# Route and Experts as one stage, the first modulation row spread by TensorE, and the first four experts fetched without waits between them

## What was changed

There are three parts. `Modulation` of layer 0 no longer goes through DRAM for its own row: TensorE multiplies a broadcast identity column with the row tile (4 matmuls of 128x128 by 128x512), and ScalarE and VectorE copy the result into `bc`. The other row still goes through DRAM, and `NormIn`'s SyncE waits for its store at tile 1. `Experts` is no longer a stage: each engine's part of `Route` calls it at its end, after waits on the semaphores that it needs. And the wait for a shared tile before each of the first four expert fetches is gone.

```diff
@@ -116,6 +116,8 @@
 
         eng.drain().then_inc(self.stage_done, 1)
         eng.wait_ge(self.stage_done, 5 * n)
+        if n % 2 == 0:
+            eng.drain()
 
 
 def wait_some(eng, sem, value):
@@ -282,11 +284,11 @@
 
     PAIRS = KT // 2
     COLS = 4 * BANK
-    BIAS_AT, GAIN_AT, ROW_AT = 6 * KT * P, 6 * KT * P + BANK, 6 * KT * P + 2 * BANK
+    BIAS_AT, GAIN_AT, ROW_AT = 6 * KT * P, 6 * KT * P + BANK, 19 * BANK
 
     def __init__(self, m, layer, norm):
         super().__init__(m)
-        self.product, self.rows, self.biased, self.ready, self.stored = self.signals("mod", "product rows biased ready stored")
+        self.product, self.rows, self.biased, self.ready, self.spread = self.signals("mod", "product rows biased ready spread")
         self.layer, self.norm = layer, norm
         self.pair = [self.own(f"weights_part{i}") for i in range(self.PAIRS)]
 
@@ -315,9 +317,10 @@
         m, L = self.m, self.layer
         act.wait_ge(self.ready, 1)
         for s in range(4):
-            act.dma_start(m.modrow[L, :, s * BANK:(s + 1) * BANK],
-                          self.bank_row(self.ROW_AT)[32 * s:32 * s + 2, :]).then_inc(self.stored, 16)
-        act.wait_ge(self.stored, 64)
+            act.dma_start(m.modrow[L, 1:2, s * BANK:(s + 1) * BANK],
+                          self.bank_row(self.ROW_AT)[32 * s + 1:32 * s + 2, :]).then_inc(self.norm.mods, 16)
+        act.wait_ge(self.spread, 1)
+        self.nc.scalar.copy(m.bc[:, 0:D], m.ps[:, 3 * BANK:5 * BANK])
 
     def pe(self, pe):
         m, te = self.m, self.nc.tensor
@@ -327,6 +330,13 @@
                 last = te.matmul(m.ps[32 * s:32 * s + 32, 0:BANK], m.cond[:, k, :],
                                  self.chunk(k)[:, s * BANK:(s + 1) * BANK], start=(k == 0), stop=(k == KT - 1))
         last.then_inc(self.product, 1)
+
+        pe.wait_ge(self.ready, 1)
+        for pair in ((2, 3), (0, 1)):
+            for s in pair:
+                last = te.matmul(m.bank(1 + s), m.ident[:, 32 * s:32 * s + 1].broadcast_to([P, P]),
+                                 self.bank_row(self.ROW_AT), start=True, stop=True)
+            last.then_inc(self.spread, 1)
 
     def dve(self, dve):
         m, v = self.m, self.nc.vector
@@ -338,6 +348,8 @@
         half = slice(2 * 32, 4 * 32)
         v.scalar_tensor_tensor(row[half, :], row[half, :], 1.0, self.bank_row(self.GAIN_AT)[half, :],
                                ALU.add, ALU.mult).then_inc(self.ready, 1)
+        dve.wait_ge(self.spread, 2)
+        v.tensor_copy(m.bc[:, D:2 * D], m.ps[:, BANK:3 * BANK])
 
 
 class NormIn(Stage):
@@ -418,6 +430,8 @@
             if L or t >= 2:
                 self.load_tile(sp, t)
             if t == 1:
+                if L == 0:
+                    sp.wait_ge(self.mods, 64)
                 self.load_rows(sp, 1, self.mods_ctx)
             if L and t >= 1:
                 self.store_x(sp, t - 1)
@@ -450,7 +464,8 @@
 
     def act(self, act):
         m, a = self.m, self.nc.scalar
-        self.load_rows(act, 0, self.mods)
+        if self.layer:
+            self.load_rows(act, 0, self.mods)
         for t in range(NT + 2):
             if t < NT:
                 x = m.st[:, (t % 2) * D:(t % 2 + 1) * D]
@@ -484,7 +499,8 @@
 
     def dve(self, dve):
         m, v = self.m, self.nc.vector
-        dve.wait_ge(self.mods, 16 * (3 if self.layer else 2))
+        if self.layer:
+            dve.wait_ge(self.mods, 48)
         for t in range(NT + 1):
             if self.side:
                 for q in range(1, 3):
@@ -1515,6 +1531,7 @@
         self.ys = [self.own(f"tile_move{i}") for i in range(2)]
         self.scattered = m.sem(f"route_scattered_{layer}")
         self.layer, self.n, self.experts = layer, tiles, experts
+        self.mine += experts.mine
 
     def gt(self, at, n):
         return self.m.gt[:, at:at + n]
@@ -1537,15 +1554,13 @@
         sp.dma_start(m.regs[0:1, 0:4 * P], m.block_expert.rearrange("c b -> (c b)").unsqueeze(0)).then_inc(self.regs_in, 16)
         sp.wait_ge(self.regs_in, 16)
         for r in range(EARLY):
-            sp.wait_ge(self.y_sb, n - 6 + r)
             expert = self.experts.expert(sp, r)
             self.experts.load_gate_up(sp, expert, r)
             self.experts.load_down(sp, expert, r)
         sp.wait_ge(self.scattered, 16 * n * TOPK)
         sp.dma_start(m.slots[:, :, :].rearrange("p b c -> p (b c)"), self.table_rows()).then_inc(self.table, 16)
-        for i in range(2):
-            sp.wait_ge(self.ys[i], 8 * n)
-        sp.wait_ge(self.table, 16)
+        sp.wait_ge(self.down, n)
+        self.experts.sync(sp)
 
     def multiply(self, engine, t):
 
@@ -1571,6 +1586,7 @@
             g.indirect_dma_start(out=m.slot_table, out_offset=bass.IndirectOffsetOnAxis(
                 ap=self.gt(self.DK + i, 1).bitcast(I32), axis=0), in_=ent[:, i, :], in_offset=None).then_inc(self.scattered, 16)
         self.experts.first_rows(pool)
+        self.experts.pool(pool)
 
     def h_tile(self, t):
         return lambda k: self.m.ht[:, k * TOK + t * P:k * TOK + (t + 1) * P]
@@ -1606,6 +1622,8 @@
                 self.ranks(pe)
         turn_h(n - 1)
         down(n - 1)
+        pe.wait_ge(self.regs_in, 16)
+        self.experts.pe(pe, self.y_sb, n)
 
     def ranks(self, pe):
 
@@ -1650,6 +1668,7 @@
         act.wait_ge(self.regs_in, 16)
         self.experts.hold(act, 0, 0)
         y_out(n - 1)
+        self.experts.act(act)
 
     def dve(self, dve):
         m, v, n = self.m, self.nc.vector, self.n
@@ -1706,7 +1725,10 @@
             self.multiply(v, t).then_inc(self.h_made, 1)
         dve.wait_ge(self.table, 16)
         self.experts.first_lists(dve)
-
+        dve.wait_ge(self.regs_in, 16)
+        for i in range(2):
+            dve.wait_ge(self.ys[i], 8 * n)
+        self.experts.dve(dve)
 
     def pass_tables(self, dve, pad, pend, filled, incl):
 
@@ -1942,7 +1964,7 @@
             pool.wait_ge(self.xl[parity], ((final + (5 - parity)) // 2) * 64)
         settle(pool, self.pool_settled)
 
-    def pe(self, pe):
+    def pe(self, pe, banks_read, count):
         m, te = self.m, self.nc.tensor
 
         def two_units(out, lhs, first, second, start, stop):
@@ -1974,7 +1996,9 @@
         pe.sem_inc(self.down)
 
         def body(b, parity, first):
-            if not first:
+            if first:
+                pe.wait_ge(banks_read, count)
+            else:
                 turn_h(b - 1)
             rank = self.rank(pe, 0, b)
             pe.wait_ge(self.held_gu, 2 * b + 1)
@@ -2169,9 +2193,9 @@
         experts = [Experts(m, 0, NT, norm[1]), Experts(m, 1, LT, output)]
         out = [MixOut(m, 0, NT), MixOut(m, 1, LT)]
         stages = [Setup(m), Modulation(m, 0, norm[0]), norm[0], EvenProjections(m), Fourier(m, out[0]), out[0],
-                  Route(m, 0, NT, experts[0]), experts[0],
+                  Route(m, 0, NT, experts[0]),
                   norm[1], OddProjections(m), Attention(m, out[1]), out[1],
-                  Route(m, 1, LT, experts[1]), experts[1], output][:upto]
+                  Route(m, 1, LT, experts[1]), output][:upto]
         block = ctx.enter_context(nc.Block())
 
         @block.sync
```

## The program it belongs to

```python
def modulate(h, shift, scale):
    return h * (1 + scale) + shift
...
for l in range(DEPTH):                      # DEPTH = 2, D_MODEL = 1024
    sh1, sc1, gt1, sh2, sc2, gt2 = modulation(c, ada_w[l], ada_b[l])     # silu(c) @ w + b, in six parts
    h = modulate(rms_norm(x, norm1_g[l]), sh1, sc1)                      # x: 1024 tokens; ctx: 256 more
    ...
    y = even_mixer(h, ...)                                               # layer 1: odd_mixer
    x = x + gt1 * y
    h2 = modulate(rms_norm(x, norm2_g[l]), sh2, sc2)
    x = x + gt2 * moe(h2, ...)

def moe(xf, router_w, router_b, w1, w3, w2, sw1, sw3, sw2):
    scores = jax.nn.sigmoid((xf @ router_w).astype(jnp.float32))
    _, idx = lax.top_k(scores + router_b, TOP_K)                         # 6 of 64 experts
    g = jnp.take_along_axis(scores, idx, axis=-1)
    g = g / (jnp.sum(g, axis=-1, keepdims=True) + 1e-20) * ROUTED_SCALE
    return routed_experts(xf, idx, g, w1, w3, w2) + swiglu(xf, sw1, sw3, sw2)
```

## Where the time went without the edit

| | before |
|---|---|
| time, median of 3 | 3126.18 us |
| profiled execution, its own time | 3126.06 us |
| its span | 3124.3 us |
| granted TensorE clock, mean | 0.959 |
| TensorE (PE) busy | 2837.9 us (91%) |
| VectorE (DVE) busy | 1118.1 us (36%) |
| ScalarE (ACT) busy | 1184.6 us (38%) |
| GpSimd (POOL) busy | 976.4 us (31%) |
| DMA, mean over the span | 227 GB/s |

### One profiled run, no edit

The page is one execution under the profiler, slowest core; times in us unless marked ns, Lnnn a source line. Parts: engine busy times, 40 slices in busy tenths (PEclk is TensorE's granted clock), DMA queues, the critical chain, the costliest instruction groups (busy, mean ns, idle before and its releaser), DMA issues. The chain is left out here.

```text
span 3124.3 us, 44477 instructions
## 1 busy us (share of the span) xinstructions
PE 2837.9 (91%) x12367; PEld 1229.0 (39%) x12368; DVE 1118.1 (36%) x1820; ACT 1184.6 (38%) x1332; POOL 976.4 (31%) x951
## 2 busy tenths in 40 slices
PE   3999989987999999999958998889889999999995
PEld 1445544443333333333315544445433333333332
DVE  1311215532333333333326633745612333333332
ACT  1211002212555555555532102742125555555550
POOL 1100010045455555445520000100065555545550
PEclk7999999998999999999988999999899999999997
DMA  8430356416988987999685102013168899999985
GB/s 336 182 142 1 120 199 239 182 64 250 310 288 298 327 318 249 380 366 323 184 289 210 38 1 58 1 62 141 49 223 292 294 363 355 366 382 365 362 310 182
DMA packets 152915, 710.65 MB, mean 227 GB/s; under 512 B 38438, under 2 KB 39746, under 8 KB 96132
## 3 DMA queue, kind: packets, MB, share of 16 engines
q1 hardware_dynamic: 91348, 539.96, 43.7%
q0 software_dynamic: 58160, 157.64, 19.1%
q10 hardware_dynamic: 3328, 12.08, 1.1%
HBM read 623.60 MB, written 121.52 MB: 238 GB/s over the span
## 5 line engine op out<-in xcount | busy, mean ns | idle before, releaser
L1950 PE MATMUL ps<-arena,bc 128*64 x2224 | 987.5, 597 | 41.9 <-issue 29.8
L1951 PE MATMUL ps<-ht,bc 128*64 128x512 f32 x2224 | 987.7, 597 | 0.0
L1909 POOL DMA_INDIRECT bc<-h,kv x580 | 585.5, 1010 | 223.7 <-issue 178.4
L2008 ACT COPY ht<-arena 128x2048 f32 x282 | 521.9, 1897 | 155.2 <-issue 89.8
L1950 PE MATMUL ps<-arena,st 128*64 x1112 | 511.7, 604 | 26.6 <-issue 18.9
L1950 PEld LDWEIGHTS ps<-arena,bc 128*64 128x64 f32 x2224 | 295.7, 138 | 604.3 <-issue 601.7
L1951 PE MATMUL ps<-ht,st 128*64 128x512 f32 x1112 | 511.7, 604 | 0.0
L1951 PEld LDWEIGHTS ps<-ht,bc 128*64 128x64 f32 x2224 | 295.7, 138 | 0.0
L2039 DVE STREAM_TRANSPOSE bc<-bc 128x1024 f32<-128x1024 f32 x141 | 290.2, 2058 | 10.4 <-DMA bc<-h,kv 9.1
L1950 PEld LDWEIGHTS ps<-arena,st 128*64 128x64 f32 x1112 | 154.6, 140 | 348.1 <-issue 348.1
L2022 ACT COPY ht<-arena 128x2048 f32 x139 | 264.2, 1901 | 42.7 <-DMA arena<-exp_w_down 37.8
(11 more groups left out here) (255 smaller groups left out, 2981.7 us busy)
## 6 DMA issues: line engine op xcount, KB each, us to landing
arena<-exp_w_gate SPq DMA_DIRECT2D x128, 1024.0 KB, 9.3
arena<-exp_w_up SPq DMA_DIRECT2D x128, 1024.0 KB, 15.9
arena<-exp_w_down SPq DMA_DIRECT2D x128, 1024.0 KB, 17.0
arena<-ada_w POOLq DMA_DIRECT2D x40, 1024.0 KB, 8.0
xres<-st SPq DMA_DIRECT2D x28, 512.0 KB, 3.5
arena<-y SPq DMA_DIRECT2D x28, 512.0 KB, 4.8
y<-gt SPq DMA_DIRECT2D x20, 512.0 KB, 5.9
bc<-h,kv POOLq DMA_INDIRECT x580
```

What stands on the lines that cost most here:

```text
L1909: g.indirect_dma_start(out=self.rows(parity)[:, c * 256:(c + 1) * 256], out_offset=None, in_=h2, in_offset=bass.IndirectOffsetOnAxis(ap=m. ...
L1950: te.matmul(out[0:UNIT], lhs[:, 0:UNIT], first, start=start, stop=stop)
L1951: return te.matmul(out[UNIT:P], lhs[:, UNIT:P], second, start=start, stop=stop)
L2008: a.copy(held[:, k], ring[:, k]).then_inc(self.held_gu, 1)
```

## Timing with the edit

| | before | after |
|---|---|---|
| time, median | 3123.18 us (4 runs, 3118.84 to 3129.6) | 3104.44 us (4 runs, 3103.43 to 3107.01) |
| profiled execution, its own time | 3126.06 us | 3107.01 us |
| its span | 3124.3 us | 3105.3 us |
| granted TensorE clock, mean | 0.959 | 0.959 |

What follows compares the result with a forecast made beforehand. TensorE, busy 91% of the span, was taken as the bound, so only its idle stretches could give time: 14 + 10 + 9 + 3 = 36 us, predicting 3090 us, range 3073 to 3110 us.

Steps and rivals of the forecast that it cites:

- The join: Where Route meets Experts: without the meeting TensorE starts when the rows are turned, 10 us earlier in layer 0, 9 in layer 1.
- the expert loops keep the lead: Expert loops of both layers: they stay bound by TensorE and keep the time gained before them; no size of its own.
- The burst: Early expert fetches, 12 transfers of 1 MB per layer: they move fetches TensorE doesn't wait for; priced at nothing.
- The strongest way to slower: The burst holds up GpSimd's scatter into the slot table, first rows 34 us late per layer: 3158 us; slower had chance 0.06.
- The start: First modulation row spread by TensorE, not through DRAM: VectorE gains about 16 us, 14 kept because of the third tile.
- The start-up of TensorE: First matmuls after the join's idling: a pause of 5 us instead of 15 saves 1.5 us per layer, 3 us.

## Looking back

### Why the prediction was right in its direction and in its joins, and where its sum was too large

The forecast was 36 us faster, 3090 us within 3073 to 3110; measured were 18.7 us, 3104.44 us. The time lies in the range because the range was wide: the gain that was forecast is nearly twice the measured one. The main cause of the gain is the join of Route and Experts: TensorE starts the expert loop 9.8 us earlier in layer 0 and 8.9 us earlier in layer 1, and with the join alone the kernel took 3115.31 us beside 3125.67, 10.4 us less. The second cause is the start, which gives 8 us in the trace; with the spread of the row alone the kernel took 3120.53 us beside the same 3125.67, 5.1 us less. The rest of the 36 us didn't come. In what follows, the lead is how much earlier a matmul starts than the same matmul in the kernel before.

**The join, forecast 10 and 9 us: right where TensorE starts the loops.** TensorE stood idle 15.0 us before the first expert matmul although the rows it needed had been turned 10 us earlier; what held it was the meeting of the engines. SyncE, which waits for the store of the last shared tile, came to it at 755.7 us; the last to come was GpSimd, whose drain behind the gathers of two row blocks lasted 12.37 us, until 762.2 (before; ns shortest, median, longest; first and last start):

```profile
L117 POOLq DRAIN  x2: 41/6204/12366, 749.8 to 762.3; - x2
```

With the wait on the meeting gone it starts 0.3 us after the turn, in every joined kernel that was run (steps of 9.8 or 9.9 us in layer 0, 8.8 to 8.9 in layer 1). That the expert loops keep the lead was right for the first loop, where it shrank in none of these kernels; in the second it shrank by 1.2 us with the change.

**The burst, forecast nothing: right.** These are the first four expert fetches without waits between them. With the four paced as before the changed kernel took 3105.25 us, the same within its runs. The strongest way to slower, a scatter held up by the burst, did not come about: the load of the finished slot table was issued at 726.8 us instead of 737.1, 10.3 us earlier where TensorE was 8.2 us ahead.

**The start, forecast 14 us: 8 measured. This is the first step that failed.** The prediction took the row's way through DRAM (27.7 us of waiting on VectorE) as the path, and took off 2 us for the third token tile. The row did come 17 us earlier: its spread took 5.58 us, where the prediction allowed 8.5 (from matmuls of 1.06 us, though the slowest in the rows it used took 1.11). But TensorE runs a second stream in that stage, the weights of the other modulation parts, which GpSimd fetches in 1 MB pieces, and waits for its second piece until 59.0 us, 67.1 before. That stream begins when the stage begins (40.3 us instead of 46.6), and not when the row arrives, so the long wait for the row had partly been spent on it already. And between the first and the second piece GpSimd's queue has eight loads of bias and gain, which look small (before; KB each, us from issue to landing):

```profile
kv<-ada_b POOLq DMA_DIRECT2D x4, 192.0 KB, 12.0
...
arena<-norm_g POOLq DMA_DIRECT2D x4, 64.0 KB, 11.9
```

Together they are 1 MB, as much as a piece, and they move at half the rate. GpSimd's queue (q0) after, from 45 to 47 us in the first piece and from 48 to 52 us in the eight loads (packets, MB, share of the 16 DMA engines):

```profile
q0 software_dynamic: 102, 0.84, 99.7%
...
q0 software_dynamic: 301, 0.83, 98.6%
```

Worked out from the bytes in the records of that queue, the first piece moved from 52.2 to 57.2 us before, the eight loads until 62.1 and the second piece until 65.2; after, the first moved from 44.6 to 47.5, the loads until 52.3 and the second until 56.8. The first piece begins 7.6 us earlier, and takes 2.9 us instead of 5.0: before, two broadcast loads, one of them the row's own that the change took away, had half of the engines beside it. The eight loads take about the same. The second piece takes 4.5 us instead of 3.1, since SyncE's queue (q1), with the other row and the token tiles, is now busy beside it; after, from 53 to 56 us, and before, from 63 to 65 us:

```profile
q0 software_dynamic: 103, 0.80, 67.5%
q1 hardware_dynamic: 99, 0.36, 31.1%
```

```profile
q0 software_dynamic: 109, 0.78, 97.2%
```

That makes 8.4 us, and TensorE starts 2.3 us after the last bytes instead of 1.9, which leaves the 8.0. The queues' sharing fits what the Trainium skill says on the page "DMA: Bandwidth & Descriptors", in "Queues, rings and completion order": each DMA engine goes round the queues that have work for it. The trace agrees as far as it goes: 103 packets of one queue and 99 of the other in those 3 us.

The DMA engines had little room besides. From 45 to 50 us, before and then after (us of the window; busy us of PE, PEld, DVE, ACT, POOL; granted clock, busy share of the DMA engines, GB/s), 2.4 of 5 us were free before and nothing after:

```profile
45.00:50.00 5.00, 0.00 (x0) 0.00 (x0) 0.00 (x0) 2.43 (x3) 3.40 (x6) 0.50 0.52 133
```

```profile
45.00:50.00 5.00, 3.03 (x16) 1.77 (x16) 3.58 (x6) 0.79 (x2) 1.41 (x3) 0.50 1.02 315
```

Two runs moved transfers out of the way, and neither gave the start more than 1 us. With the other row's broadcast load moved later the second piece came at 60.1 us, no earlier, because the token tiles took its place beside the eight loads, which then lasted until 55.1 us. With three pieces issued ahead of the eight loads the second piece let TensorE go at 50.8 us, but the loads then ran from 53.9 to 62.9 us ahead of the fourth piece, which held TensorE until 67.95. The order decides which matmul waits; what the queue has to move decides how much is kept.

**The start-up of TensorE, forecast 3 us: nothing gained in layer 0, 3.4 us lost in layer 1. This is the second step that failed.** The idea was that a pause of 5 us instead of 15 shortens the stretch of slow matmuls. It doesn't: the slow matmuls of layer 0 lasted 5.2 us before (765.3 to 770.5) and 5.2 us after (747.3 to 752.5), at a granted clock of 0.50, the 1.2 GHz level. Nor is that length fixed: with the spread of the row alone it was 2.6 us after the same pause of 15.0, with the join alone 2.6 us after 5.1. In layer 1 the whole second block ran at that level too (matmuls of 1.06 us at 2336.5 us, against 0.59 in the second block before), and that took the 3.4 us. Of the five joined kernels, three had that slow second block (with the change, with the join alone, with three weight pieces ahead of the eight loads) and two did not (with the paced fetches, with the other row's load later). So it is the fixed price neither of the join nor of the burst; why it falls where it does was not tried.

**The end of the joined stage, in the forecast nothing: 1.4 to 1.9 us lost per layer.** The semaphores of both stages are now cleared in one go behind the last scatter. Clears at the end of layer 0's experts, first before, then after (count; ns shortest, median, longest; first and last start):

```profile
L2183 SPq EVENT_SEMAPHORE_RANGE_CLEAR  x23: 25/30/30, 1624.1 to 1625.3; - x23
```

```profile
L2207 SPq EVENT_SEMAPHORE_RANGE_CLEAR  x42: 25/28/34, 1607.6 to 1610.0; - x42
```

From the start of the last scatter to the first instruction of the next stage it took 10.5 us before and 12.3 us after in layer 0, 12.5 and 14.4 us in layer 1 (10.7 and 13.0 us in a second profile of the kernel before). 1.1 us of each is the 19 more clears, 0.4 us a longer drain on GpSimd. This is part of the join's price: the clears were behind the shared expert before, inside the 10 us that the join took away.

The lead from end to end: 8.0 us at the start and 0.2 up to the first join, 9.8 at the join, 3.5 within the first expert loop, 6.1 lost where it ends and 1.7 up to the second join, 8.9 at that join, 3.4 lost in the second block, 2.2 regained within the second loop, 1.9 lost where it ends and 0.7 behind it. That is 18.8 us, beside 18.9 by the last matmuls of the two profiles and 18.7 between the medians. The 6.1 us are not all the change's: in a second profile of the kernel before the same place took 5.4 us longer than in the first, and against it the changed kernel lost 0.7 us there. The gains of 3.5 and 2.2 us within the loops were not explained.

### What to carry to other kernels

When a wait on the path is taken away, look for the next stream that the same engine needs, and when that stream starts: a wait is worth what is left of it after everything that used it to catch up. A meeting of all engines between two stages costs the wait for the slowest part that the next stage doesn't need yet; replacing it by waits on what each engine needs gave the forecast 10 and 9 us where the loops start, some 10 us in the time by itself, while moving loads that no engine waits for gave nothing. On a queue in order, count the bytes and the rate of everything ahead of the load that is waited for. Profile the kernel before twice before explaining a few microseconds at one place.

### What the runs showed of the hardware that was not expected

- The length of the slow stretch of TensorE at the start of the expert loop in layer 0 didn't follow the pause: it was 5.2 us after a pause of 15.0 and after one of 5.2 us, and 2.6 us after 15.0 and after 5.1 us in two other kernels, at a granted clock of 0.50.
- A semaphore clear takes 28 ns on SyncE but one follows the other every 57 ns: 42 of them took 2.4 us.
- GpSimd's drain at the end of the joined stage took 3.29 us in layer 0 in the changed kernel, with the join alone and with the paced fetches, and 2.87 us in both profiles of the kernel before and with the spread alone. The runs don't show why.
- Eight loads of bias and gain, each broadcast to 32 partitions, moved 0.83 MB in 4 us with the DMA engines full, where a 1 MB weight piece on the same queue moved 0.84 MB in 2 us. The runs don't show why.
- Those eight loads between the first and the second weight piece kept TensorE waiting at 420 us into the kernel, 9.0 us against 2.4 with the loads behind the first three pieces: on a queue in order, small loads ahead of a large one that is waited for aren't small.
